# Merged branch outputs of a hybrid mixer: three of its four weight slots handled as pairs of chunks

## The chip, the cores and the metric

The kernel runs on one core of a Trainium2 chip, in one launch. The metric is the device time of an execution in microseconds (us), lower is better. The engines are named as in the profile: PE is TensorE's matmuls and PEld its weight loads, DVE is VectorE, ACT ScalarE, POOL GpSimd, and SP the engine whose queue issues nearly all weight transfers.

## The reference

Two blocks follow each other, each two layers deep, on a sequence of 256 positions with 1024 channels, all in float32. The change touches the mixer of block 1 only, and there the place where the outputs of three attentions are turned into one merged value. Cut to that:

```python
# o_fox: 6 heads x 64 = 384 wide; o_dsa and o_sb: 5 heads x 64 = 320 wide
g = jax.nn.sigmoid(gates.reshape(b, s, N_BRANCH, D_MODEL))
merged = g[:, :, 0] * (o_fox @ w_fox_out) + g[:, :, 1] * (o_dsa @ w_dsa_out) + g[:, :, 2] * (o_sb @ w_sb_out)
return merged @ w_out
```

The widths 384 and 320 matter: 384 rows of a contraction fill the 128 rows of the array three times, 320 fill it two and a half times. So each of the branches dsa and sb ends with a product of only 64 rows, half of the array.

## The kernel before

Everything is held transposed: channels lie on the 128 partitions and the 256 positions (S) along the free axis. The merged value `hsT` has eight chunks (C = 8) of 128 channels each. For every chunk `m` PE makes three products, each in a PSUM bank of its own:

- fox: three matmuls with 128 rows (line 1267),
- dsa and sb: two matmuls with 128 rows each (line 1274), and then one with 64 rows each (line 1276). The last parts of both share one chunk of `oT` and of the weights: dsa in partitions 0 to 63, sb in 64 to 127. Both half-array matmuls of a chunk stand behind all of its full ones.

Each matmul in float32 is two matmul instructions in the trace. So a chunk is 6 + 8 instructions on the full array and 4 on halves. Where L1276 starts, PE changes from the full array to half arrays, and where the next L1267 (or L1307) starts it changes back.

Banks come from a queue of eight (`free`, line 698): a matmul that opens a bank waits until the bank's last use has been read. The weights of two chunks lie in one of four ring slots, `view`; SP fills a slot again when `proj_done` says that its six products are done. Behind the four slots of the branches it loads the four slots of `w_out`.

DVE reads the banks. For each chunk (lines 2948 to 2971) it multiplies the three banks by their gates into `a4[:, 0..2]` (three instructions of 128x256), adds twice, with a drain ahead of each sum, and the second sum is `hsT[:, m]`. Then it makes the differences that the next products take, kept in `merged_t`: one instruction (t1) for chunks 0 to 3, three (t2, t3, t4) for chunks 4 to 7. After chunks 2 and 4 it also calls `make_sums`, four instructions of 128x512 on a slot of `w_out`. All of them are issued from the helper lines 2313 (`tt`), so the trace shows them under L2313 and they are told apart by their tiles: `a<-gates,bank` is a multiplication by a gate, `a<-a` the first sum, `work<-a` the second, `b<-work` or `b<-work,b` t1 or t2, `e<-...` t3 and t4, `arena<-...` `make_sums`.

Behind the branches stand the products of `w_out` (line 1307), a scheme of seven block products for each of four pairs of columns `q`. For `q = 0` they wait for DVE at two places: before the first product for `hsT` of chunks 0 to 6 (`operand_ready`, line 1291), and before the product `s2, t2`, the third that is begun anew, for t2 of chunk 7 (`t_ready`, line 1303).

POOL works at the start of this stretch on the inputs of the memory attention (lines 2131 to 2136): four instructions of 128x512 that read and write SBUF.

The mixer of block 1 runs twice (two layers), so all this happens twice in an execution, near 420 to 453 us and near 1156 to 1190 us.

Of the kernel before, what the change touches and what calls it, by code (L numbers as in the profile page):

```python
# [8 lines left out]
ALU = mybir.AluOpType  # L9
# [5 lines left out]
S = 256  # L15
T = S // P
C = D // P
DEPTH = 2
HD = 64
# [152 lines left out]
def build(nc, io, out, plan, found):  # L172
    const_at, _ = constants()
    n_const = sum(w for _, w in const_at.values())
    ctx = ExitStack()
    with ctx:
        ctx.enter_context(nc.allow_non_contiguous_dma(reason="a few broadcast vectors"))

        def sb(name, shape, dt=F32):
            return ctx.enter_context(nc.sbuf_tensor(name, shape, dt))  # L180
# [12 lines left out]
        gates = sb("gates", [P, 24, S])  # L193
# [8 lines left out]
        a4 = sb("a4", [P, 4, S])  # L202
# [14 lines left out]
        class Carve:  # L217
# [3 lines left out]
            def __call__(self, *dims):  # L221
# [21 lines left out]
        hsT = cw(C, S)  # L243
# [9 lines left out]
        oT = ca(C, S)  # L253
# [63 lines left out]
        sem = {name: ctx.enter_context(nc.semaphore(name)) for name in (  # L317
            [f"weights_in{r}" for r in range(RING)]
            + ["ident_in", "x_in0", "x_in1", "consts_in",
               "gains_in", "rows1_in", "rows2_in", "bcast_in",  # L320
               "positions_in", "mem_in",
               "down_used",
               "acc_done",
               "up_done",
               "proj_done",
# [37 lines left out]
        def seen(engine, kind):  # L363
            i = seen_at.get((engine, kind), 0)
            seen_at[engine, kind] = i + 1
            return bank[where[kind][i]]
# [17 lines left out]

        GATES_A, GATES_C = [GATES[9:11]], [GATES[11:12]]
        GATE_PAIRS, GATES_D = [GATES[a:a + 2] for a in range(12, 22, 2)], [GATES[22:24]]
        GATE_PLACES = ("xg", "gates", "xg", "scores", "xg")
        DEST1 = dict(fq=fqT, fk=fkT, iq=iqT, ik=ikT, dq=dqT, dk=dkT, sq=sqT, sk=skT, dsq=dqT, dsk=dkT,
                     gate=gates)
# [76 lines left out]
        def blocks_up(r):  # L466

            w = ring[r][:, :].rearrange("p (c n) -> p c n", n=S)
            return w[:, 0:4, 0:P], w[:, 4:8, 0:P], w[:, 0:4, P:S], w[:, 4:8, P:S]
# [6 lines left out]
        def sums_of(i, n_, js, place=sums):  # L476

            return [place[i % 3][:, k, 0:js * n_].rearrange("p (j n) -> p j n", n=n_) for k in range(4)]
# [214 lines left out]
        def _(pe):  # L693
            n = Counts()
# [3 lines left out]
            def free(kind, releaser="dve_released"):  # L698
                last = banks.oldest()
                if last:  # L700
                    pe.wait_ge(sem[last[0]], last[1])
                return bank[banks.take(kind, releaser)]
# [178 lines left out]
            def gate_pairs(count):  # L881
                b11, b12, b21, b22 = hT[:, 0:4, 0:P], hT[:, 0:4, P:S], hT[:, 4:8, 0:P], hT[:, 4:8, P:S]
                t1, t2, t3, t4 = merged_t
                for _ in range(count):
# [3 lines left out]
                    a11, a12, a21, a22 = blocks_up(slots.r)  # L888
                    s1, s2, s3, s4 = sums_of(0, P, 4, [gate_places[GATE_PLACES[q % len(GATE_PLACES)]]])
                    x_, y_ = ((free("gate_last") for _ in range(2)) if q % len(GATE_PLACES) == len(GATE_PLACES) - 1  # L890
                              else (free("gate_pair", "act_released") for _ in range(2)))
                    if q % len(GATE_PLACES) == 0:
                        pe.wait_ge(sem["gate_turned"], n("gate_turned"))
# [286 lines left out]
            def attention1():  # L1180
# [12 lines left out]
                for h in range(N_SB):  # L1193
                    b = free("attn_done")
# [8 lines left out]
                for i in range(3):  # L1203
                    b = free("attn_done")
# [5 lines left out]
                for t in range(T):  # L1210
                    w = P * (t + 1)
# [8 lines left out]
                for t in range(T):  # L1220
                    w = P * (t + 1)
# [9 lines left out]
                for i in range(N_FOX // 2):  # L1231
                    pe.wait_ge(sem["act_released"], kept + 2 * i + 2)
                    b = free("attn_done", "act_released")
# [5 lines left out]
                for t in range(T):  # L1239
                    w = P * (t + 1)  # L1240
# [9 lines left out]
                for i in range(3):  # L1250
                    pe.wait_ge(sem["act_released"], kept + min(2 * i + 2, N_DSA))
                    b = free("attn_done")
# [3 lines left out]
                        .then_inc(sem["attn_done"], 1)  # L1256
                outputs_kept = banks.released()
                banks.first((5, 6, 7))
                for m in range(C):
                    if m % 2 == 0:  # L1260
                        view, loaded = slots.next(10)
                        view = view.rearrange("p (m k n) -> p m k n", m=2, k=C)
                        pe.wait_ge(*loaded)
                    w = view[:, m % 2, :, :]
                    b = free("proj_done")
                    for k in range(3):
                        mm = pe.matmul(b[:, 0:S], w[:, k, :], oT[:, k, :], start=(k == 0), stop=(k == 2))  # L1267
                    mm.then_inc(sem["proj_done"], 1)
                    if m == 0:
                        pe.wait_ge(sem["dve_released"], outputs_kept)  # L1270
                    two = [free("proj_done") for _ in range(2)]
                    for b, own in zip(two, ((3, 4), (5, 6))):
                        for k in own:
                            pe.matmul(b[:, 0:S], w[:, k, :], oT[:, k, :], start=(k == own[0]), stop=False)  # L1274
                    for b, p0 in zip(two, (0, HD)):
                        pe.matmul(b[:, 0:S], w[p0:p0 + HD, 7, :], oT[p0:p0 + HD, 7, :], start=False, stop=True)\  # L1276
                          .then_inc(sem["proj_done"], 1)
                merged = n.value("operand_ready")
                b11, b12, b21, b22 = hsT[:, 0:4, 0:P], hsT[:, 0:4, P:S], hsT[:, 4:8, 0:P], hsT[:, 4:8, P:S]
# [3 lines left out]
                for q in range(4):  # L1283
# [13 lines left out]
                    for a, b_, out_, snap, steps, ends in (  # L1297
# [8 lines left out]
                        for c in steps:  # L1306
                            mm = pe.matmul(out_, a[:, c, :], b_[:, c, :], start=(snap == 0 and c == 0), stop=(c == 3),  # L1307
                                           skip_group_check=True)
# [285 lines left out]
            b = free("attn_done")  # L1594
# [39 lines left out]
            b = free("norm_done")  # L1634
# [455 lines left out]
        def _(pool):  # L2090
# [59 lines left out]
            def gate_sums(l, q):  # L2150
# [7 lines left out]
                a11, a12, a21, a22 = blocks_up(r)  # L2158
                s1, s2, s3, s4 = sums_of(0, P, 4, [gate_places[GATE_PLACES[q]]])
                pool.tensor_tensor(s1, a21, a22, ALU.add)  # L2160
# [143 lines left out]
        def _(v):  # L2304
            n = Counts()
# [6 lines left out]
            def tt(out_, a, b, op):  # L2312
                return v.tensor_tensor(out_, a, b, op)  # L2313
# [147 lines left out]
            def make_sums():  # L2461

                i = made[0]
                made[0] += 1
                loaded, _, (r, js, place) = sum_slots[i]
                if i >= 3:
                    v.wait_ge(sem[sum_slots[i - 3][1][0]], sum_slots[i - 3][1][1])
                v.wait_ge(sem[loaded[0]], loaded[1])
                a11, a12, a21, a22 = blocks_up(r) if js is None else blocks_down(r, js)
                s1, s2, s3, s4 = sums_of(i, P, 4, place) if js is None else sums_of(i, S, js, place)  # L2470
                tt(s1, a21, a22, ALU.add)
                tt(s3, a11, a21, ALU.subtract)
                v.drain()
                tt(s2, s1, a11, ALU.subtract)
                v.drain()
                tt(s4, a12, s2, ALU.subtract).then_inc(sem["sums_made"], 1)
# [351 lines left out]
            def mixer1(l):  # L2828
# [42 lines left out]
                for t in range(T):  # L2871
                    w = P * (t + 1)
                    for g in sharing(N_FOX):
                        v.wait_ge(sem["attn_done"], n("attn_done"))
                        b = seen("dve", "attn_done")
# [7 lines left out]
                for t in range(T):  # L2883
                    w = P * (t + 1)
                    for g in sharing(N_IDX):
                        v.wait_ge(sem["attn_done"], n("attn_done"))
                        b = seen("dve", "attn_done")[:, :].rearrange("p (h k) -> p h k", h=2)
# [9 lines left out]
                for t in range(T):  # L2897
                    w = P * (t + 1)
                    less_max(sc[:, t, :, 0:w], t, N_FOX, w)
                    v.drain()  # L2900
                for t in range(T):
                    w = P * (t + 1)
# [19 lines left out]
                for t in range(T):  # L2922
                    w = P * (t + 1)
                    for g in sharing(N_DSA):
                        v.wait_ge(sem["attn_done"], n("attn_done"))
                        b = seen("dve", "attn_done")[:, :].rearrange("p (h k) -> p h k", h=2)
                        k = len(g)
# [4 lines left out]
                for t in range(T):  # L2932
                    w = P * (t + 1)
# [3 lines left out]
                for t in range(T):  # L2937
                    w = P * (t + 1)
# [6 lines left out]
                outputs(lambda i: oT[:, (3, 4, 7)[i], :], 3, (0, HD))  # L2945
                v.drain().then_inc(sem["weighed"], 1)
                v.wait_ge(sem["gates_ready"], n("gates_ready"))
                for m in range(C):
                    for k in range(3):
                        v.wait_ge(sem["proj_done"], n("proj_done"))  # L2950
                        tt(a4[:, k, :], gates[:, C * k + m, :], seen("dve", "proj_done")[:, 0:S], ALU.mult)\
                            .then_inc(sem["dve_released"], 1)
                    v.drain()
                    tt(a4[:, 0, :], a4[:, 0, :], a4[:, 1, :], ALU.add)
                    v.drain()
                    tt(hsT[:, m, :], a4[:, 0, :], a4[:, 2, :], ALU.add).then_inc(sem["operand_ready"], 1)
                    v.drain()
                    t1, t2, t3, t4 = (t_[:, m % 4, :] for t_ in merged_t)
                    if m < 4:
                        tt(t1, hsT[:, m, P:S], hsT[:, m, 0:P], ALU.subtract)  # L2960
                    else:
                        ins = tt(t2, hsT[:, m, P:S], t1, ALU.subtract)
                        if m == C - 1:
                            ins.then_inc(sem["t_ready"], 1)
                        tt(t3, hsT[:, m, P:S], hsT[:, m - 4, P:S], ALU.subtract)
                        v.drain()
                        ins = tt(t4, hsT[:, m, 0:P], t2, ALU.subtract)
                        if m == C - 1:
                            ins.then_inc(sem["t_ready"], 1)
                    if m in (2, 4):  # L2970
                        make_sums()

            def out1(gained):

# [387 lines left out]
```

## Time and profile before

| | |
|---|---|
| median of 3 executions | 2167.17 us (2167.09 to 2169.62) |
| span of the profiled execution | 2164.6 us |
| PE busy | 2155.3 us (100%) |
| DVE busy | 1461.5 us (68%) |
| ACT busy | 590.6 us (27%) |
| POOL busy | 414.4 us (19%) |
| matmul instructions | 17380 |

The span runs from the first to the last instruction of one profiled execution. The timed executions also hold what lies around it: their median is 2.6 us above this span. PE is busy in all of the span on the average, since its matmuls overlap and their ends are modelled. A busy PE is therefore not a PE at its peak, and stalls of a few tenths of a microsecond show only in the starts of the instructions, which is where this document reads them. A time such as 423.85 is counted from the span's start. Where a row says `x6`, six instructions of one kind are merged into it: the start is that of the first and the duration reaches to the end of the last.

### The profile page before, as it was taken

The page shows a single profiled execution, that of the slowest core. Times are in us where ns is not written, and L with a number is a line of the kernel's source. Part 1 is how long each engine was busy: PE and PEld are TensorE (multiplying, and loading weights), DVE is VectorE, ACT ScalarE, POOL GpSimd, SP SyncE. Part 2 cuts the span into 40 slices and gives each one's busy share as a digit, 9 for nine tenths or more (in the row PEclk, how much of TensorE's full clock was granted, in tenths as well). Part 3 has the DMA queues.
Part 4 walks back from the last instruction along what each step waited for, and adds up shares of the span by engine and source line. Part 5 has one row for each costly group of instructions (what it writes and reads, how often), then busy time and mean ns, then how long its engine had stood idle before and what let it go on. Part 6 is the DMA issues. An engine that isn't in the chain of part 4 may idle for free.

```text
span 2164.6 us, 43396 instructions
## 1 busy us (share of the span) xinstructions
PE 2155.3 (100%) x17380; PEld 2068.6 (96%) x17380; DVE 1461.5 (68%) x3075; ACT 590.6 (27%) x1584; POOL 414.4 (19%) x586
## 2 busy tenths in 40 slices
PE   9999999999999999999999999999999999999998
PEld 9999999899999999999998999999989999889998
DVE  6775856786666566568477766665758774768775
ACT  2210233512121022004433222201425520434530
POOL 1110003600111011100153001101214431313440
PEclk9999999999999999999999999999999999999999
DMA  9556654443665566466544445555636646637653
GB/s 256 167 164 179 164 138 127 137 148 118 183 167 160 172 166 168 164 170 164 146 118 129 164 131 163 165 181 141 183 99 174 171 157 166 176 98 180 164 164 109
DMA packets 571602, 340.35 MB, mean 157 GB/s; under 512 B 45333, under 2 KB 567433, under 8 KB 571401
## 3 DMA queue, kind: packets, MB, share of 16 engines
q1 hardware_dynamic: 566736, 335.46, 54.9%
q8 instruction: 137, 2.24, 0.4%
q10 hardware_dynamic: 4392, 1.08, 0.2%
q0 software_dynamic: 272, 1.05, 0.1%
q14 instruction: 65, 0.52, 0.1%
HBM read 336.49 MB, written 1.05 MB: 156 GB/s over the span
## 4 chain that ended last, share of the span: by engine, by line
PE 85%; issue 8%; POOLq 3%; POOL 2%; DVE 1%; DVEq 0%; ACT 0%; ACTq 0%
PE bank L1031 39%; PE bank L1109 16%; PE bank L714 9%; PE bank L782 4%; PE bank L723 3%; PE bank L899 3%; PE bank L1307 2%; PE bank L1274 1%; PE bank L1267 1%; POOLq L2218 1%; POOL arena L2220 1%; PE bank L1156 1%; PE bank L1456 1%; POOLq L2236 1%; PE bank L1276 0%
## 5 line engine op out<-in xcount | busy, mean ns | idle before, releaser
L1031 PE MATMUL bank<-work,arena 128*128 128x128 f32 x3000 | 376.2, 275 | 0.1
L1031 PEld LDWEIGHTS bank<-work,arena 128*128 128x128 f32 x3000 | 355.2, 192 | 0.3 <-ACT dmask L1893 0.3
L2313 DVE TENSOR_TENSOR arena<-ring 128x512 f32<-128x512 f32 (+1 forms) x410 | 281.7, 728 | 97.4 <-PE bank L1109 76.3
L1031 PE MATMUL bank<-hT,ring 128*128 128x128 f32 x2352 | 310.8, 275 | 0.1
L1031 PEld LDWEIGHTS bank<-hT,ring 128*128 128x128 f32 x2352 | 286.6, 192 | 1.1 <-DVE work L2313 0.7
L1109 PE MATMUL bank<-gates,arena 128*128 128x128 f32 x1584 | 216.1, 275 | 0.0
L1109 PEld LDWEIGHTS bank<-gates,arena 128*128 128x128 f32 x1584 | 196.2, 192 | 0.0
L1031 PE MATMUL bank<-work,ring 128*128 128x128 f32 x1240 | 163.1, 275 | 0.0
L1663 ACT ACTIVATE hT<-xT 128x512 f32<-128x512 f32 x48 | 30.1, 629 | 466.1 <-DVE xT L2316 440.0
L2313 DVE TENSOR_TENSOR arena<-arena,ring 128x512 f32<-128x512 f32 (+1 forms) x205 | 141.6, 691 | 15.7 <-issue 0.4
L2313 DVE TENSOR_TENSOR arena<-ring,arena 128x512 f32<-128x512 f32 (+1 forms) x205 | 140.6, 686 | 15.6 <-issue 0.4
L714 PE MATMUL bank<-xg,ring 128*128 128x256 f32 x672 | 150.7, 380 | 0.0
L1031 PEld LDWEIGHTS bank<-work,ring 128*128 128x128 f32 x1240 | 150.6, 192 | 0.0
L2095 POOL TENSOR_TENSOR small<-small 128x2 f32<-128x2 f32 x17 | 13.8, 813 | 704.5 <-DVE small L2310 682.2
L714 PEld LDWEIGHTS bank<-xg,ring 128*128 128x128 f32 x672 | 125.4, 190 | 16.6 <-DVE xg L2309 0.8
L1109 PE MATMUL bank<-work,ring 128*128 128x128 f32 x1056 | 138.5, 275 | 0.0
L1031 PE MATMUL bank<-hT,arena 128*128 128x128 f32 x1000 | 132.1, 275 | 0.0
L1109 PEld LDWEIGHTS bank<-work,ring 128*128 128x128 f32 x1056 | 128.0, 192 | 0.0
L2118 POOL TENSOR_TENSOR gates<-work 128x128 f32<-128x128 f32 x66 | 34.3, 520 | 459.8 <-DVE work L2313 459.8
L1031 PEld LDWEIGHTS bank<-hT,arena 128*128 128x128 f32 x1000 | 121.7, 192 | 0.0
L714 PE MATMUL bank<-hT,ring 128*128 128x256 f32 x544 | 121.0, 381 | 0.0
L714 PEld LDWEIGHTS bank<-hT,ring 128*128 128x128 f32 x544 | 102.3, 190 | 15.7 <-issue 1.7
(466 smaller groups left out, 3558.1 us busy)
## 6 DMA issues: line engine op xcount, KB each, us to landing
ring<-in_ffn_w_gu SPq DMA_DIRECT2D x174, 512.0 KB, 5.2
ring<-in_w_in SPq DMA_DIRECT2D x126, 512.0 KB, 5.1
ring<-in_ffn_w_down SPq DMA_DIRECT2D x112, 512.0 KB, 4.5
ring<-in_ffn_w_up SPq DMA_DIRECT2D x84, 512.0 KB, 5.3
ring<-in_w_out SPq DMA_DIRECT2D x16, 1024.0 KB, 5.1
ring<-in_ca_w_kv SPq DMA_DIRECT2D x8, 1024.0 KB, 5.4
ring<-in_ffn_w_down SPq DMA_DIRECT2D x24, 256.0 KB, 2.9
ring<-in_w_in SPq DMA_DIRECT2D x20, 256.0 KB, 4.1
```

The source lines that it names most:

```text
L714: mm = pe.matmul(b[0:width, 0:S], view[:, c, a:a + width], src[:, c, :], start=(k == 0), stop=(k == C - 1))
L723: mm = pe.matmul(b[:, 0:width], src[:, c, t * P:(t + 1) * P], view[:, c, 0:width], start=(c == 0), stop=(c == C - 1))
L782: return pe.matmul(acc(m), view[0:r, k % 2, m * P:(m + 1) * P], self.src[0:r, self.order[k], :], start=(k == 0 and m % 2 == 0), stop=(k == ...
L899: mm = pe.matmul(out_, a[:, c, :], b_[:, c, :], start=(c == 0), stop=(c == 3))
L1031: mm = pe.matmul(out_, a[:, c, :], b_[:, c, :], start=(start and c == 0), stop=(c == 3), skip_group_check=True)
L1109: mm = pe.matmul(bank[4 * half + where_][:, S * part + P * m:S * part + P * (m + 1)], stat[name][:, k, P * m:P * (m + 1)], moving, start=( ...
L1156: mm = pe.matmul(b[p0:p0 + HD, S - w:S], v, pt[:, a:a + w], start=(k == 0), stop=(k == len(parts) - 1), skip_group_check=True)
L1267: mm = pe.matmul(b[:, 0:S], w[:, k, :], oT[:, k, :], start=(k == 0), stop=(k == 2))
L1307: mm = pe.matmul(out_, a[:, c, :], b_[:, c, :], start=(snap == 0 and c == 0), stop=(c == 3), skip_group_check=True)
L1663: ins = act.activation(hT[:, 2 * k:2 * k + 2, :], xT[:, 2 * k:2 * k + 2, :], ACT.Square)
L2118: pool.tensor_tensor(t1, b12, b11, ALU.subtract)
L2313: return v.tensor_tensor(out_, a, b, op)
```

## The change

The eight chunks are no longer handled one by one but in five groups, (0, 1), (2, 3), (4, 5), (6) and (7). For a group of two PE makes the fox products of both chunks, then the full matmuls of dsa and sb of both, and then the four half-array products of the pair in one stretch. DVE follows the new order of the banks: both fox products first (the second one into `a4[:, 3]`), then for each chunk dsa, sb and the merging of that chunk. The number of matmuls, of DVE instructions, of drains and of transfers is the same. `make_sums` still stands behind chunks 2 and 4, and the groups (6) and (7) run as before.

```diff
+        BRANCH_TILES = ((0, 1), (2, 3), (4, 5), (6,), (7,))
...
-                for m in range(C):
-                    if m % 2 == 0:
+                for ms_ in BRANCH_TILES:
+                    if ms_[0] % 2 == 0:
                         view, loaded = slots.next(10)
                         view = view.rearrange("p (m k n) -> p m k n", m=2, k=C)
                         pe.wait_ge(*loaded)
-                    w = view[:, m % 2, :, :]
-                    b = free("proj_done")
-                    for k in range(3):
-                        mm = pe.matmul(b[:, 0:S], w[:, k, :], oT[:, k, :], start=(k == 0), stop=(k == 2))
-                    mm.then_inc(sem["proj_done"], 1)
-                    if m == 0:
+                    for m in ms_:
+                        b = free("proj_done")
+                        for k in range(3):
+                            mm = pe.matmul(b[:, 0:S], view[:, m % 2, k, :], oT[:, k, :], start=(k == 0), stop=(k == 2))
+                        mm.then_inc(sem["proj_done"], 1)
+                    if ms_[0] == 0:
                         pe.wait_ge(sem["dve_released"], outputs_kept)
-                    two = [free("proj_done") for _ in range(2)]
-                    for b, own in zip(two, ((3, 4), (5, 6))):
-                        for k in own:
-                            pe.matmul(b[:, 0:S], w[:, k, :], oT[:, k, :], start=(k == own[0]), stop=False)
-                    for b, p0 in zip(two, (0, HD)):
-                        pe.matmul(b[:, 0:S], w[p0:p0 + HD, 7, :], oT[p0:p0 + HD, 7, :], start=False, stop=True)\
+                    half_rows = []
+                    for m in ms_:
+                        for own, p0 in (((3, 4), 0), ((5, 6), HD)):
+                            b = free("proj_done")
+                            for k in own:
+                                pe.matmul(b[:, 0:S], view[:, m % 2, k, :], oT[:, k, :], start=(k == own[0]), stop=False)
+                            half_rows.append((b, m, p0))
+                    for b, m, p0 in half_rows:
+                        pe.matmul(b[:, 0:S], view[p0:p0 + HD, m % 2, 7, :], oT[p0:p0 + HD, 7, :], start=False, stop=True)\
                           .then_inc(sem["proj_done"], 1)
...
-                for m in range(C):
-                    for k in range(3):
-                        v.wait_ge(sem["proj_done"], n("proj_done"))
-                        tt(a4[:, k, :], gates[:, C * k + m, :], seen("dve", "proj_done")[:, 0:S], ALU.mult)\
-                            .then_inc(sem["dve_released"], 1)
-                    v.drain()
-                    tt(a4[:, 0, :], a4[:, 0, :], a4[:, 1, :], ALU.add)
-                    v.drain()
-                    tt(hsT[:, m, :], a4[:, 0, :], a4[:, 2, :], ALU.add).then_inc(sem["operand_ready"], 1)
+                def merge(m, fox):
+                    v.drain()
+                    tt(a4[:, 1, :], fox, a4[:, 1, :], ALU.add)
+                    v.drain()
+                    tt(hsT[:, m, :], a4[:, 1, :], a4[:, 2, :], ALU.add).then_inc(sem["operand_ready"], 1)
                     v.drain()
...
+                def gated(k, m, dst):
+                    v.wait_ge(sem["proj_done"], n("proj_done"))
+                    tt(dst, gates[:, C * k + m, :], seen("dve", "proj_done")[:, 0:S], ALU.mult)\
+                        .then_inc(sem["dve_released"], 1)
+
+                for ms_ in BRANCH_TILES:
+                    for m in ms_:
+                        gated(0, m, (a4[:, 0, :], a4[:, 3, :])[m - ms_[0]])
+                    for m in ms_:
+                        for k in (1, 2):
+                            gated(k, m, a4[:, k, :])
+                        merge(m, (a4[:, 0, :], a4[:, 3, :])[m - ms_[0]])
```

## Rows read from the trace of the kernel before

**Rows 1.** The page: busy time by engine, and TensorE's granted clock in tenths
```profile
PE 2155.3 (100%) x17380; PEld 2068.6 (96%) x17380; DVE 1461.5 (68%) x3075; ACT 590.6 (27%) x1584; POOL 414.4 (19%) x586
...
PEclk9999999999999999999999999999999999999999
```
**Rows 2.** Waits, 423 to 453.2 us: who for whom, total, times, longest
```profile
PEld bank L1276 <- issue: 2.7, 8, 0.3
PEld bank L1267 <- issue: 2.3, 7, 0.3
DVE a L2313 <- PE bank L1276: 1.9, 1, 1.9
```
**Rows 3.** Timeline of PE, 419.9 to 428 us: start, duration, instructions
```profile
423.21 0.70 PE L1276 MATMUL bank<-arena,ring 64*128 64x256 f32 x4
423.85 1.56 PE L1267 MATMUL bank<-arena,ring 128*128 128x256 f32 x6
425.25 1.89 PE L1274 MATMUL bank<-arena,ring 128*128 128x256 f32 x8
427.06 0.70 PE L1276 MATMUL bank<-arena,ring 64*128 64x256 f32 x4
```
**Rows 4.** The same view, 359.5 to 364.3 us: a longer stretch on half arrays
```profile
361.77 0.60 PE L1214 MATMUL bank<-arena 64*128 64x256 f32 x4
362.20 0.60 PE L1177 MATMUL bank<-dmask,consts 64*128 64x256 f32 x4
```
**Rows 5.** Timeline of DVE, 418.8 to 457 us
```profile
423.95 0.75 DVE L2313 TENSOR_TENSOR a<-gates,bank 128x256 f32<-128x256 f32 x2 [1.86 <-PE bank L1276]
...
431.35 1.08 DVE L2313 TENSOR_TENSOR a<-gates,bank 128x256 f32<-128x256 f32 x3
...
433.74 1.29 DVE L2313 TENSOR_TENSOR arena<-ring 128x512 f32<-128x512 f32 x2
...
436.48 1.08 DVE L2313 TENSOR_TENSOR a<-gates,bank 128x256 f32<-128x256 f32 x3
...
438.87 1.23 DVE L2313 TENSOR_TENSOR a<-gates,bank 128x256 f32<-128x256 f32 x3
...
447.70 1.08 DVE L2313 TENSOR_TENSOR a<-gates,bank 128x256 f32<-128x256 f32 x3
...
450.67 1.08 DVE L2313 TENSOR_TENSOR a<-gates,bank 128x256 f32<-128x256 f32 x3
...
452.86 0.29 DVE L2313 TENSOR_TENSOR b<-work,b 128x128 f32<-128x128 f32 x1
```
**Rows 6.** Timeline of all engines, 436 to 460 us: PE behind the branches
```profile
450.81 1.16 PE L1307 MATMUL bank<-work,ring 128*128 128x128 f32 x8
...
452.70 0.61 PE L1307 MATMUL bank<-work,ring 128*128 128x128 f32 x4
...
453.20 1.16 PE L1307 MATMUL bank<-b,arena 128*128 128x128 f32 x8
```
**Rows 7.** The same view, second layer, 1153 to 1200 us
```profile
1189.20 0.29 DVE L2313 TENSOR_TENSOR b<-work,b 128x128 f32<-128x128 f32 x1
...
1189.55 1.16 PE L1307 MATMUL bank<-b,arena 128*128 128x128 f32 x8
```
**Rows 8.** DVE and POOL side by side, 418 to 436 us
```profile
423.57 1.27 POOL L2131 TENSOR_TENSOR work<-work 128x512 f32<-128x512 f32 x1 [6.86 <-ACT work L2016]
...
424.80 1.55 DVE L2313 TENSOR_TENSOR a<-a 128x256 f32<-128x256 f32 x1
...
427.62 1.27 POOL L2136 TENSOR_TENSOR work<-work 128x512 f32<-128x512 f32 x1
...
432.52 0.43 DVE L2313 TENSOR_TENSOR a<-a 128x256 f32<-128x256 f32 x1
```
**Rows 9.** The SP queue, 427 to 429 us: the first slot of w_out
```profile
427.83 0.37 SPq L512 DMA_DIRECT2D ring<-in_w_out  x1
```
**Rows 10.** DMA issues, 420 to 460 us: KB each, median us to landing
```profile
ring<-in_w_out SPq DMA_DIRECT2D x4, 1024.0 KB, 5.1
```
**Rows 11.** Waits of PE's weight loads in the whole span
```profile
PEld bank L906 <- ACT work L1820: 1.7, 2, 1.0
PEld bank L1579 <- DVEq L3293: 1.2, 1, 1.2
```

## The prediction

> **What bounds the kernel now.** I read the busy times first: PE is busy in all of the span, DVE in 68%, and TensorE's granted clock is full in every slice [rows 1]. By that page alone a change that takes time from PE should help. So I went to the stretch that is changed and read its waits: between 423 and 453.2 us DVE waits for PE once, for 1.9 us, at the first chunk, and PE shows only its own short gaps of 0.3 us at L1276 and L1267, where it changes between the full array and halves [rows 2]. The rest has to be read from the starts. PE makes a chunk every 3.85 us (427.06 less 423.21) [rows 3]. DVE multiplies, sums and differences a chunk in 2.39 us (436.48 to 438.87) while only t1 is made, in 2.97 us (447.70 to 450.67) from chunk 4 on, and each of the two `make_sums` takes it 2.74 us (433.74 to 436.48) [rows 5]. At the front DVE has spare time; from chunk 4 on it has none: chunk 4's three multiplications take 1.23 us and not the usual 1.08, a last wait of 0.15 us for PE, and from there DVE runs without a pause to t2 of chunk 7, which starts at 452.86 and takes 0.29 us [rows 5]. PE begins the products of `w_out` at 450.81, spends two and a half of them, and its next product begins at 453.20, 0.05 us after t2 has ended at 453.15; the four instructions ahead began at 452.70, so it came some 0.1 to 0.2 us too early and waited [rows 6]. The second layer ends alike: t2 ends at 1189.49, PE's product begins at 1189.55 [rows 7]. So the wait that ends last here is PE's for t2. PE's time in the branches is worth something only as far as it lets DVE begin earlier.
>
> **What the pairs give PE.** In an unbroken stretch on half arrays four instructions take 0.43 us (361.77 to 362.20), two at a time, so 0.216 us for 256 columns [rows 4]. A chunk has 14 full instructions and two such steps on halves, 16 x 0.216 = 3.46 us; the period is 3.85, so one change to halves and back costs 0.39 us [rows 3, 4]. A pair costs 32 x 0.216 + 0.39 = 7.30 us and not 7.70. Three pairs in each of two layers save 6 x 0.39 = 2.3 us of PE.
>
> The row shows a cost at each change, and the Trainium skill states its cause, TensorEngine Tiling (Array Packing), Key Properties: changing the tiling mode drains the TensorE, while changing only the tile doesn't. By that rule alone the change is a gain; what it would be worth is the first rival below.
>
> **What the pairs cost DVE.** dsa and sb of a group's first chunk now come only when the whole pair is through its full matmuls. In the first group the halves begin 14 full instructions later, at 423.21 + 3.02 = 426.23, in the second 7.30 later, at 433.53, in the third at 440.83. DVE reads such a bank 0.74 us after the halves begin (423.21 to 423.95) [rows 3, 5], so at 426.97, 434.27 and 441.57. Until then it can only do the fox products, 0.33 us each (1.08 less 0.75) [rows 5]. Without its fox product a chunk costs DVE 2.06 us up to chunk 3, 2.64 from chunk 4 on.
>
> First group: from 426.97, two chunks and the fox products of 2 and 3 are 4.78 us, done at 431.75. Before, DVE took 5.0 us for chunk 0 behind 423.95 in place of 2.06, because its sums stood beside POOL's (the first sum took 1.55 us, a later one 0.43) [rows 5, 8]. POOL's last of these instructions ends at 428.89 [rows 8], so at most 1.3 us of this is left, and even all 2.95 would only bring 434.70. DVE is ready near 433 and waits for 434.27: neither this gain nor the first group's delay counts any more.
>
> From 434.27 on DVE has: chunk 2 2.06, `make_sums` 2.74, chunk 3 2.06, fox of 4 and 5 0.66, chunk 4 2.64, `make_sums` 2.74, chunk 5 2.64, chunk 6 2.97, and to the start of t2 of chunk 7 2.19 (450.67 to 452.86), together 20.70. At chunk 4 it stands at 441.79, behind PE's 441.57, and it never waits again. t2 starts at 454.97 where it started at 452.86: **2.1 us later**. In plain words, the old order gave DVE chunk 2 early enough to have its `make_sums` behind it when chunk 4 came; now DVE is idle for over 1 us ahead of chunk 2 and pays for it at the end.
>
> **What PE waits for then.** PE is through the branches at 450.81 - 3 x 0.39 = 449.64. DVE begins chunk 6 at 449.81 (the sum above without its last two terms) and has its `hsT` about 2.1 us later, just ahead of where its t2 begins, at 451.9; so PE stands 2.3 us. The two and a half products (450.81 to 453.20 less the wait, 2.24 us) then end near 454.15, and PE stands again until t2's end, 455.26. It goes on at 455.31 for 453.20 before. Behind it DVE and PE both run 2.1 us later in the same order, so nothing is given back. The other work that the change moves is covered: the fox product of a second chunk takes a bank early, but no bank is asked for that DVE hasn't read (the closest, for chunk 5's dsa at 438.9, was read at 434.7); the order of the eight banks is unchanged. SP's slots come free when a pair is done, 0.4 us or more earlier than now; the first slot of `w_out` was asked for at 427.83 and takes 5.1 us [rows 9, 10], and DVE wants it at 436.3, no longer at 433.74.
>
> **Sum.** 2 layers x 2.1 = +4.2 us: a span of 2168.8 for 2164.6. The timed median stands 2.6 us above that span, so 2167.2 + 4.2 = **2171.4 us**, 0.19% more. The one operation that the trace doesn't show is a stretch of eight instructions on halves behind full ones. Bounds: the second four cost 0.43 (as in rows 4) or, if the change were paid again, 0.83; the latter makes DVE's entry at chunk 2 0.4 later, 0.8 in both layers. A gain beyond rows 4 is excluded, since two halves at a time is what the array has. I take 0.43. DVE's durations repeat within 0.01 us, but a chunk's sums could meet something that I don't see; 0.3 us a layer either way covers it.
>
> **Rivals.** (1) PE's time is what counts: the busy times speak for it [rows 1], and the time would be 2167.2 - 2.3 = 2164.8. Against it stands the place at 453.20, where PE waits for t2 already. It needs DVE to get through its chain 3 us faster than its rows add up to. 6%. That is also what the cited rule alone would give.
> (2) The delay is real but partly given back, because something behind the branches (the slots of `w_out`, the memory attention's inputs) had PE waiting for it at a fixed time. One layer's worth would give 2169.3. I found no such wait of PE. 7%.
> (3) Slower: the change of arrays isn't saved, the long stretch pays it again. DVE then enters chunk 2 at 434.67 and the end moves 2.5 us a layer: 2172.2, above by 0.23%. That decides as soon as the halves' stretch lasts 0.3 us longer than 1.07. 12%.
> (4) Slower: the clock. PE now stands 2.3 and 1.1 us with 2.2 us of work between them. The longest waits of PE in the trace are 1.0 and 1.2 us, and the granted clock stayed at 2.4 GHz through them [rows 1, 11]. If it fell to 1.2 GHz, the 2.2 us of work would take 4.5 (1.1 of it beyond the second pause) and the 4.3 us of the rest of q = 0 would take twice as long: up to 5.4 us a layer, 2182.2 with both, 2176.8 with one. 5%. The Trainium skill, TensorE: Matmul & The Clock Gate, section on HAM oscillation, warns that pauses in a stream of matmuls let the gate fall back; no row here shows that for pauses of this size.
>
> **Chances.** The forecast has the remaining 70%. This measurement can tell about 0.2% from no change, 4.3 us, and 4.2 lies at that edge: I give 40 of the 70 to within 0.2%, 30 to slower. With (1) and (2) on the side of no change and (3) and (4) slower: same 0.53, slower 0.46 (of (3) a little may fall short), faster 0.01. The range leaves out (1), (4) and part of (2): 2169.2 to 2173.0.
>
> **What would show it.** In the changed trace: a pair's period of 7.3 us on PE; DVE idle for 1 to 1.3 us ahead of chunk 2, waiting for L1276's successor; no idle time of DVE behind it; the first `w_out` product 2.3 us behind the last half-array product; and t2 of chunk 7 starting 2.1 us later behind the first fox matmul than now. It is wrong if PE shows no new wait ahead of L1307, or if DVE waits for PE again at chunk 4 or 6.

## The result

The changed kernel takes 2172.39 us (median of 11 executions, 2171.79 to 2172.96), the kernel before 2167.26 (11 executions, 2166.84 to 2169.62). That is 5.1 us more, a ratio of 1.0023 with a 95% interval of 1.0015 to 1.0031: slower, a little beyond what this measurement can tell from no change. Beside the experiments below, the kernel before took 2167.4 to 2167.7.

The page of the changed kernel shows nearly nothing of it (span, busy time by engine, and the chain that ended last by engine). Busy times and matmul counts are those of before; only DVE's share in the chain that ended last has risen, from 1% to 3%, and PE's fallen from 85% to 83%.

```profile
span 2170.5 us, 43382 instructions
PE 2155.7 (99%) x17380; PEld 2071.8 (95%) x17380; DVE 1458.4 (67%) x3075; ACT 590.9 (27%) x1584; POOL 414.2 (19%) x586
PE 83%; issue 8%; DVE 3%; POOLq 3%; POOL 2%; DVEq 1%; ACT 0%; ACTq 0%
```

The stretch itself shows all of it. The waits of the first layer's stretch in the changed kernel, from 421 to 457 us (who for whom, total, times, longest):

```profile
DVE a L2317 <- PE bank L1280: 5.1, 2, 3.7
...
PE bank L1311 <- DVE work L2317: 2.4, 1, 2.4
DVE a L2317 <- PE bank L1268: 2.0, 2, 1.1
PEld bank L1280 <- issue: 1.7, 5, 0.3
PEld bank L1268 <- issue: 1.5, 5, 0.3
...
PEld bank L1311 <- DVE b L2317: 0.3, 1, 0.3
```

Lines have moved: L1268 and L1277 make the full products, L1280 the halves, L1311 the products of `w_out`, L2317 is DVE's helper. The gaps of 0.3 us, 8 ahead of halves and 7 behind them in [rows 2], are now 5 and 4; the fifth at L1268 stands ahead of the first fox matmul, which the window of [rows 2] leaves out. That is what the change means them to be. What is new is that DVE waits for halves twice, where it did once, and that PE waits 2.4 us for DVE's `work<-a`, the sum that makes `hsT`. PE's timeline of the same kernel, 419.5 to 462 us:

```profile
421.00 2.86 PE L1268 MATMUL bank<-arena,ring 128*128 128x256 f32 x12
...
427.24 1.14 PE L1280 MATMUL bank<-arena,ring 64*128 64x256 f32 x8
428.31 2.86 PE L1268 MATMUL bank<-arena,ring 128*128 128x256 f32 x12
...
434.55 1.14 PE L1280 MATMUL bank<-arena,ring 64*128 64x256 f32 x8
...
449.99 0.70 PE L1280 MATMUL bank<-arena,ring 64*128 64x256 f32 x4
453.06 1.13 PE L1311 MATMUL bank<-work,ring 128*128 128x128 f32 x8 [2.37 <-DVE work L2317]
454.03 1.47 PE L1311 MATMUL bank<-b,arena 128*128 128x128 f32 x8
455.29 1.06 PE L1311 MATMUL bank<-work,ring 128*128 128x128 f32 x4
456.32 1.91 PE L1311 MATMUL bank<-b,arena 128*128 128x128 f32 x8
458.07 1.06 PE L1311 MATMUL bank<-work,arena 128*128 128x128 f32 x8
```

A pair takes 434.55 - 427.24 = 7.31 us for 2 x 3.85 before [rows 3]. And DVE's timeline, where the second group's dsa product is waited for and the chain to t2 begins:

```profile
433.05 0.74 DVE L2317 TENSOR_TENSOR a<-gates,bank 128x256 f32<-128x256 f32 x2
435.28 0.75 DVE L2317 TENSOR_TENSOR a<-gates,bank 128x256 f32<-128x256 f32 x2 [1.49 <-PE bank L1280]
...
442.15 1.41 DVE L2317 TENSOR_TENSOR a<-gates,bank 128x256 f32<-128x256 f32 x4
...
453.79 1.08 DVE L2317 TENSOR_TENSOR a<-gates,bank 128x256 f32<-128x256 f32 x3
...
455.98 0.29 DVE L2317 TENSOR_TENSOR b<-work,b 128x128 f32<-128x128 f32 x1
```

DVE stands 1.49 us ahead of chunk 2 and never again; t2 of chunk 7 starts at 455.98 and PE's product that needs it at 456.32. To compare kernels whose stretch begins at different times, everything below is counted from the first fox matmul of the stretch in the profiled execution (419.99 and 1156.36 us before). The columns are worked out from the starts of single instructions: of t2 of chunk 7 on DVE; of the first `w_out` matmul; of the third product begun anew, which needs t2; and of the last `w_out` matmul. Two numbers in a cell are the two layers, where they differ by more than 0.03.

| kernel | t2 starts | first w_out | product with t2 | last w_out | time, us | before beside it |
|---|---|---|---|---|---|---|
| before | 32.86 | 30.81 | 33.20 | 56.71 | 2167.26 | |
| the change | 34.98 | 32.06 | 35.32 | 59.58 / 58.83 | 2172.39 | 2167.26 |
| the change again | 34.95 | 32.05 | 35.30 | 58.81 | 2172.09 | 2167.40 |
| filled | 34.97 | 31.97 | 35.32 | 58.83 | 2171.90 | 2167.69 |
| pair45 | 35.53 | 32.63 | 35.88 / 36.24 | 59.39 / 59.96 | 2173.52 | 2167.63 |
| pair01 | 33.38 | 30.47 | 33.73 | 57.24 | 2168.44 | 2167.63 |
| before_lean | 32.77 | 30.81 | 33.15 | 56.63 | 2166.68 | 2167.69 |
| after_lean | 32.61 | 29.70 | 32.96 | 56.47 | 2166.01 | 2167.69 |
| sums17 | 32.00 | 29.62 | 32.35 | 56.54 | 2167.34 | 2167.63 |
| before_sums27 | 32.78 | 30.81 | 33.15 | 57.32 | 2168.44 | 2167.63 |
| moved | 32.00 | 29.62 | 32.35 | 55.86 | 2167.80 | 2167.40 |
| moved_two | 31.98 | 30.02 | 32.35 | 55.83 | 2167.57 | 2167.40 |
| before_moved | 32.77 | 30.81 | 33.15 | 56.63 | 2169.25 | 2167.40 |

The change moves t2 by 34.98 - 32.86 = 2.12 us in either layer, and the end of the stretch by the same 2.12 us in the second layer, but by 2.87 in the first. The profiled span is 5.9 us longer; 1.0 us of that stands ahead of the stretch already (it begins at 421.00 for 419.99) and arises in the first 12 us, where nothing was changed. The other kernels here show 0.2 to 0.9 us there, so it isn't the change's: the one profiled execution of the kernel before was a short one. Over all executions the median span of the changed kernel is 2170.3 us, and that of the kernel before, taken beside the experiments, 2165.3 to 2165.6.

### The profile page after: what moved, and what is told of

Its sections match the earlier page's. It is cut to its first block, busy times and chain, and to the rows that moved or that the text cites. A ratio compares the mean times of both kernels' runs of the same rounds, so it can differ in the third digit from the quotient of the medians.

```text
span 2170.5 us, 43382 instructions
## 1 busy us (share of the span) xinstructions
PE 2155.7 (99%) x17380; PEld 2071.8 (95%) x17380; DVE 1458.4 (67%) x3075; ACT 590.9 (27%) x1584; POOL 414.2 (19%) x586
## 4 chain that ended last, share of the span: by engine, by line
PE 83%; issue 8%; DVE 3%; POOLq 3%; POOL 2%; DVEq 1%; ACT 0%; ACTq 0%
PE bank L1032 39%; PE bank L1110 16%; PE bank L715 9%; PE bank L783 4%; PE bank L724 3%; PE bank L900 3%; PE bank L1311 2%; POOLq L2222 1%; POOL arena L2224 1%; PE bank L1277 1%; PE bank L1157 1%; DVE arena L2320 1%; PE bank L1460 1%; DVE arena L2317 1%; DVE a L2317 1%
## 5 line engine op out<-in xcount | busy, mean ns | idle before, releaser
L2317 DVE TENSOR_TENSOR arena<-ring 128x512 f32<-128x512 f32 (+1 forms) x410 | 282.0, 728 | 97.0 <-PE bank L1110 79.3
L2317 DVE TENSOR_TENSOR arena<-arena,ring 128x512 f32<-128x512 f32 (+1 forms) x205 | 141.6, 691 | 15.7 <-issue 0.4
L2317 DVE TENSOR_TENSOR arena<-ring,arena 128x512 f32<-128x512 f32 (+1 forms) x205 | 140.0, 683 | 15.6 <-issue 0.4
```

## Experiments

### Does each pair cost its share, or does the last late bank decide?

pair45 has one pair only, chunks 4 and 5.

```diff
-        BRANCH_TILES = ((0, 1), (2, 3), (4, 5), (6,), (7,))
+        BRANCH_TILES = ((0,), (1,), (2,), (3,), (4, 5), (6,), (7,))
```

> The change with one pair only, chunks 4 and 5; all other chunks run one by one. Theory (DVE's chain from the first late bank on sets the end, a pair delays the bank that DVE would take next, and only the latest such entry counts): DVE enters chunk 4 about 3.0 us later than before, where it has no spare time, and t2 of chunk 7 comes 2.7 us later in each layer. With nothing for a slower clock that is 2167.3 + 5.4 = 2172.7, as slow as the three pairs or slower. Rival A (each pair costs its share): a third of the change's 5.1 us, 2169.0. Rival B (PE's time counts): 2 x 0.39 us faster, 2166.5. If TensorE's clock falls in the new pause, up to 1 us a layer more.

Measured: 2173.52 us (2172.78 to 2173.83), 5.9 above before, ratio 1.0028 (1.0017 to 1.0038). One pair costs as much as three; a third of the change's cost, or a gain, is out. The timeline of DVE in pair45, first layer:

```profile
439.21 0.74 DVE L2317 TENSOR_TENSOR a<-gates,bank 128x256 f32<-128x256 f32 x2
442.73 0.75 DVE L2317 TENSOR_TENSOR a<-gates,bank 128x256 f32<-128x256 f32 x2 [2.78 <-PE bank L1280]
```

It has done both fox products and stands 2.78 us until the pair's halves come. t2 comes 2.67 us later than before, as the chain from chunk 4 gives it. Two layers of that are 5.3 us; in the profiled execution TensorE's clock fell in the second layer as well and added 0.57 (see below).

pair01 has the first pair only, where DVE has time to spare.

```diff
-        BRANCH_TILES = ((0, 1), (2, 3), (4, 5), (6,), (7,))
+        BRANCH_TILES = ((0, 1), (2,), (3,), (4,), (5,), (6,), (7,))
```

> The change with one pair only, chunks 0 and 1, where DVE has spare time. Theory: the delay of the first banks is mostly made good before chunk 4, partly because DVE's sums no longer stand beside POOL's four instructions; t2 of chunk 7 comes 0.4 us earlier (nothing of POOL's in the way) to 0.5 us later (POOL's last instruction in the way) in each layer: 2166.5 to 2168.3, within 0.1% of before. Rival A (each pair costs its share): 2169.0. In the trace DVE should wait for PE no more at chunk 2.

Measured: 2168.44 us (2168.13 to 2168.80), 0.8 above before, ratio 1.0005 (0.9996 to 1.0014): no difference that can be told. In the trace t2 comes 0.52 us later, at the upper end of what was expected. The timeline of DVE and POOL in pair01, first layer, shows what is left of the delay by POOL: the last of POOL's four instructions (its own row is the second here) still stands beside the first sum.

```profile
427.37 0.75 DVE L2317 TENSOR_TENSOR a<-gates,bank 128x256 f32<-128x256 f32 x2 [3.66 <-PE bank L1280]
...
428.03 1.27 POOL L2140 TENSOR_TENSOR work<-work 128x512 f32<-128x512 f32 x1
428.57 1.01 DVE L2317 TENSOR_TENSOR a<-a 128x256 f32<-128x256 f32 x1 [0.45 <-issue]
...
429.66 0.43 DVE L2317 TENSOR_TENSOR work<-a 128x256 f32<-128x256 f32 x1
```

0.45 us of standing and a sum of 1.01 in place of 0.43: 1.0 us lost, where the kernel before lost 2.95 [rows 5, 8]. So the same edit costs 0.5 us a layer at the front and 2.7 at chunk 4. It isn't the pair that has a price but its place. The pair (2, 3) wasn't run alone; that the change's own 2.1 us begin there is read from DVE's wait of 1.49 us ahead of chunk 2 and from its running without a wait behind it.

### Is PE's saving real, and who takes it?

before_lean and after_lean are the two kernels with the same DVE work left out: of the two `make_sums` in the branches only the last instruction remains, so the products of `w_out` are made with wrong sums.

```diff
-                tt(s1, a21, a22, ALU.add)
-                tt(s3, a11, a21, ALU.subtract)
-                v.drain()
-                tt(s2, s1, a11, ALU.subtract)
-                v.drain()
+                if not lean:
+                    tt(s1, a21, a22, ALU.add)
+                    tt(s3, a11, a21, ALU.subtract)
+                    v.drain()
+                    tt(s2, s1, a11, ALU.subtract)
+                    v.drain()
...
                     if m in (2, 4):
-                        make_sums()
+                        make_sums(lean=True)
```

> The kernel before, with the first three of the four DVE instructions of the two make_sums inside the branches left out (2.1 us of DVE each; the products of w_out then use wrong sums). DVE has time to spare at chunk 7. Theory: PE alone sets the end, only its wait of 0.1 to 0.15 us a layer for t2 goes: 2167.0 (2166.8 to 2167.3). If DVE's chain bounded the kernel before by more than that, it would be up to 4.3 us a layer faster.

> The changed kernel with the same three instructions left out of the same two make_sums. Theory: PE's saving of 0.39 us a pair shows at last, since DVE no longer ends late: 1.17 us a layer below before_lean less a rest of up to 0.3 us a layer (t2 of chunk 7 is nearly on PE's heels): 2.0 us below before_lean on the same chip, 2165.0 (2164.6 to 2165.6), while it is 5.1 us above when the instructions are there. Rival (the long stretch on half arrays or the longer life of banks costs PE something): after_lean not below before_lean.

Measured: 2166.68 us (2165.93 to 2167.01) and 2166.01 (2165.41 to 2166.65). With 4.3 us of DVE's work a layer gone the kernel before ends its stretch only 0.08 us earlier: PE and DVE were balanced. The changed kernel, 5.1 us above before with that work, is 0.7 below before_lean without it. By the time alone that 0.7 can't be told from nothing; in the table the stretch of after_lean is 56.63 - 56.47 = 0.16 us shorter in each layer. PE reaches `w_out` at 29.70 for 30.81: the 1.1 us that three pairs save are there. But the forecast of 2.0 us between the two was too high; PE still stands for t2, and DVE for the last pair, as its timeline in after_lean shows:

```profile
439.91 0.74 DVE L2317 TENSOR_TENSOR a<-gates,bank 128x256 f32<-128x256 f32 x2
442.48 0.75 DVE L2317 TENSOR_TENSOR a<-gates,bank 128x256 f32<-128x256 f32 x2 [1.82 <-PE bank L1280]
...
445.12 0.69 DVE L2317 TENSOR_TENSOR arena<-ring,arena 128x512 f32<-128x512 f32 x1
```

The chain now begins at chunk 4, and the one instruction left of `make_sums`, 0.6 us, stands in it, which I hadn't counted. That before_lean is 1.0 us faster than before (ratio 0.9994, 0.9985 to 1.0003, so perhaps not at all), for 0.16 in its stretches, I can't explain; the rest lies elsewhere in the kernel and stays open.

### The 0.9 us beyond the forecast

filled is the changed kernel with needless matmuls in PE's two pauses, into banks that DVE has read.

```diff
                     if q == 0:
+                        pe.wait_ge(sem["dve_released"], branches_read - 5)
+                        for _ in range(3):
+                            pe.matmul(bank[7][:, 0:S], oT[:, 0, 0:P], oT[:, 0, :], start=True, stop=True)
                         pe.wait_ge(sem["operand_ready"], merged + 7)
...
+                        if q == 0 and snap == 1:
+                            pe.wait_ge(sem["dve_released"], branches_read)
+                            for _ in range(2):
+                                pe.matmul(bank[4][:, 0:S], oT[:, 0, 0:P], oT[:, 0, :], start=True, stop=True)
```

> The changed kernel with five needless matmuls of 256 columns in PE's two new pauses: three ahead of the wait for hsT, two ahead of the wait for t2, all into banks that DVE has read; they end before the waits do. Theory (clock): in the changed kernel the granted clock fell to 1.2 GHz for about 3.4 us in the first layer, which moved the next products by 0.75 us and more. With the pauses filled the clock stays at 2.4 GHz: 0.7 to 0.9 us faster than the change, 2171.5 (2167.3 + 4.2). Rival (the 0.9 us beyond the forecast has another cause): 2172.4, or more by what the added matmuls delay.

Measured: 2171.90 us (2171.05 to 2172.36), with before at 2167.69 on that chip: 4.2 above it, 0.5 below the change, which is less than these medians can tell apart. What it is to be compared with are the changed kernel's busy times in three stretches (from:to, length, then PE, PEld, DVE, ACT, POOL, granted clock, DMA share, GB/s):

```profile
453.00:454.40 1.40, 1.34 (x12) 1.37 (x13) 1.32 (x5) 0.17 (x1) 0.00 (x0) 1.00 1.08 376
454.40:457.90 3.50, 3.50 (x18) 3.23 (x17) 3.17 (x9) 0.38 (x2) 0.00 (x0) 0.52 0.19 67
457.90:460.00 2.10, 2.10 (x21) 2.10 (x20) 1.95 (x6) 0.28 (x1) 0.00 (x0) 0.99 0.00 0
```

From 454.4 to 457.9 the granted clock was 0.52, that is 1.2 GHz, after PE had stood for 2.4 us and worked for 1.4. The product with t2 took 1.75 us to the start of the next (456.32 to 458.07), where the second layer, at the full clock, took 0.99 (1195.64 to 1196.63):

```profile
1194.24 0.61 PE L1311 MATMUL bank<-work,ring 128*128 128x128 f32 x4
1195.64 1.16 PE L1311 MATMUL bank<-b,arena 128*128 128x128 f32 x8 [0.79 <-DVE b L2317]
1196.63 1.06 PE L1311 MATMUL bank<-work,arena 128*128 128x128 f32 x8
```

That is the 0.76 us by which the first layer ends later. In filled the same stretch of both layers has:

```profile
450.00:458.00 8.00, 7.25 (x52) 6.26 (x51) 7.26 (x20) 0.83 (x3) 0.00 (x0) 1.00 0.38 131
1189.00:1197.00 8.00, 7.68 (x55) 6.77 (x56) 7.19 (x20) 0.83 (x3) 0.00 (x0) 1.00 0.41 131
```

and both layers end at 58.83. But the clock doesn't fall each time: in the change's second layer it didn't, and not in either layer of its repetition.

> The changed kernel again, for its profile: the times relative to the first fox matmul should repeat to 0.05 us (t2 of chunk 7 at 34.98), and the last w_out matmul comes at 58.83 in a layer whose clock stays at 2.4 GHz and 0.5 to 1 us later in one in which it falls. Whether it falls, and in which layer, need not repeat. Time: 2172.4.

Measured: 2172.09 us (2171.53 to 2172.92), and its profiled execution, with a full clock in both layers, took 2171.53, the shortest of them. The one with a fall took 2172.54. Of this 1.0 us, 0.8 lies ahead of the first stretch (421.00 for 420.17), so what a fall costs can't be read from the two times; it is the 0.76 us inside the stretch. In pair45 the clock fell too, in the second layer, and cost 0.57 us (59.96 for 59.39). The spread between executions tells nothing of falls: it is 1.2 us in the changed kernel's 11 executions and 1.6 in the 29 of the kernel before that stand beside pair45.

The mean clock over a whole execution, 0.997 to 0.999, is too coarse to say of one execution whether the clock fell; every profiled execution also ends with 2 to 7 us at 1.2 GHz, which enter it. Over many executions it does say something: it was 0.998 or less in 17 of 21 executions of the changed kernel and in 6 of 7 of pair45, against 1 of 11 of filled and 12 of 89 of the kernel before. So falls are probably common with the two pauses and rare with the pauses filled. What they are worth in the median isn't settled: 5.1 and 4.7 us above before for the change and 4.2 for filled have intervals of 1.7 to 2 us either way, which overlap.

### Can the order of DVE's work give PE's saving back?

sums17 is the change with its two `make_sums` at other chunks. before_sums27 is the control without pairs; its `make_sums` stand behind chunks 2 and 7, so the place of the first differs too.

```diff
-                    if m in (2, 4):
+                    if m in (1, 7):
                         make_sums()
```

> The changed kernel with all three pairs, but the two make_sums stand behind chunks 1 and 7 in place of 2 and 4: the first fills the time in which DVE waits for chunk 2, the second leaves the chain ahead of t2. Theory: PE reaches the products of w_out 1.2 us earlier than in the kernel before and waits for t2 only about 0.4 us, so each layer ends 0.85 us earlier than before: 2167.3 - 1.7 = 2165.6, and 6.8 us below the change. If the sums behind chunk 7 are late for the second products of w_out, or DVE's delay is paid behind them, up to 2.7 us a layer come back: 2171. Rival (the pairs themselves cost time on PE, whatever DVE does): stays near 2172.

> The kernel before with its second make_sums behind chunk 7 in place of 4, no pairs. Control for sums17: PE's own 30.8 us of branches bound it then, so only the 0.1 us wait for t2 goes: 2167.1 (2166.9 to 2167.3). If moving the sums alone were the gain of sums17, this kernel would show it too (2165.6). If the sums are late behind chunk 7, it is slower than before, by the same amount as sums17 suffers.

Measured: 2167.34 us (2166.90 to 2167.92; ratio 1.0000, 0.9991 to 1.0008) and 2168.44 (2168.13 to 2169.86). With the sums out of the way the pairs no longer cost anything: 5.0 us below the change. The product with t2 comes at 32.35, 0.85 ahead of before, as expected. The time expected of sums17, 2165.6, was 1.7 us too low all the same: both kernels lose 0.7 us between there and the last `w_out` matmul, at the same place. ACT's timeline in sums17, 450 to 470 us:

```profile
459.46 0.28 ACT L1682 ACTIVATE topw<-bank 128x128 f32<-128x128 f32 x1 [0.62 <-PE bank L1311]
461.23 0.63 ACT L1667 ACTIVATE hT<-xT 128x512 f32<-128x512 f32 x1 [1.49 <-DVEq L3009]
461.77 0.26 ACT L1682 ACTIVATE topw<-bank 128x128 f32<-128x128 f32 x1
```

and PE's:

```profile
462.08 1.16 PE L1311 MATMUL bank<-e,arena 128*128 128x128 f32 x8 [0.42 <-ACT topw L1682]
```

ACT's squaring waits for DVE's x work, which the sums behind chunk 7 have made late, and the copy that PE waits for (`topw<-bank`) is queued behind it. So I had DVE do the x work first in two steps of `w_out`. That is moved; moved_two is moved without its third pair, and before_moved is the kernel before with the second `make_sums` behind chunk 7 and the same new order in `w_out`:

```diff
                     lo, hi = ([xT[:, 2 * q + j, P * t:P * (t + 1)] for t in range(T)] for j in range(2))
-                    make_sums()
+                    if q > 1:
+                        make_sums()
...
                     n("snapped", 4)
+                    if q <= 1:
+                        make_sums()
                     if q:
                         add_squares(q - 1)
```

> sums17 (three pairs, make_sums behind chunks 1 and 7), and behind it, in the first two of the four w_out steps, DVE does its x work first and the make_sums of a later step after it. In sums17 the last w_out matmul came 56.54 us behind the first fox matmul, though its third new product came 0.85 us earlier than before: PE lost 0.7 us to a copy by ACT that stood behind a squaring, which waited for DVE's x work, late by the make_sums ahead of it. Theory: with the x work first that 0.7 us goes, the last w_out matmul comes at 55.9 us for 56.71 before, 1.7 us in both layers: 2165.9 for 2167.6, and 6.5 below the change. Rival (the DVE work is only moved on and PE waits for it later, at the sums of the third or fourth step): 2167.3 as sums17.

> As moved, with pairs (0, 1) and (2, 3) only; chunks 4 to 7 one by one. PE's branches take 0.39 us longer, DVE enters chunk 4 early. Theory: both kernels end the stretch by DVE's chain to t2 of chunk 7, so the same time as moved within 0.2 us: 2165.9. If pairs still cost something once DVE's sums are placed well, the third one shows here.

> The kernel before with its second make_sums behind chunk 7 and the same order in the first two w_out steps as in moved: all that moved has but the pairs. Theory: PE's own branches bound it, so it gains only the 0.06 us a layer that PE waited for t2: 2167.5, 1.6 us above moved. If it is as fast as moved, the pairs bring nothing and the order of DVE's work is all.

Measured: moved 2167.80 us (2167.32 to 2168.46), moved_two 2167.57 (2167.19 to 2168.47), before_moved 2169.25 (2168.64 to 2169.82), before 2167.40. In the stretch it went as expected: the last `w_out` matmul of moved comes at 55.86, 0.85 us ahead of before, and of before_moved at 56.63. But the time wasn't gained. Among moved's waits, 420 to 560 us, is one of PE's weight loads that the kernel before doesn't have:

```profile
PEld bank L1032 <- ACT dmask L2032: 1.1, 1, 1.1
```

It stands at the start of the memory attention, in moved and in before_moved alike: ACT's copy is again queued behind a squaring that waits for DVE. By the starts of the matmuls around it, against those of before, it costs moved 1.2 us in the first layer and 0.9 in the second, and before_moved the same: with the 0.85 us gained in each of moved's stretches that makes the 0.4 us by which moved is slower than before, a difference that the times alone can't tell from none. The rival (the DVE work is only moved on) was right of the whole, wrong of the place. What the pairs are worth is the difference of the two kernels that have the same order of DVE's work but for the first `make_sums`: 2169.25 - 2167.80 = 1.45 us, 0.7 a layer for 0.77 in the table. The times alone don't carry that much; the table does. In sums17 against before_sums27 it is 1.1. moved_two shows that the third pair is worth nothing.

None of these beats the kernel before: the fastest whole kernel, sums17, is level with it.

## Why the prediction was right, and where it was off

**What bounds it.** The wait of PE for t2 at 453.20, and not the 68% of DVE's busy time, decided the case. Right: in before_lean 4.3 us less of DVE's work a layer gives 0.08 us, in the change 2.1 us more delay gives 2.1 us.

**PE's saving.** A pair was forecast at 7.30 us, 0.39 less than two single chunks, and measured at 7.31. The stretch of eight instructions on halves costs 0.43 more than one of four (427.24 to 428.31 is 1.07 us). Rival 3, the change of arrays paid again, is out. The Trainium skill's rule (TensorEngine Tiling (Array Packing), Key Properties), that a change of the tiling mode drains TensorE, agrees with the trace as far as it goes: a pair pays the 0.39 us once and not twice. That the time would follow it, rival 1, fell.

**DVE's chain.** 20.70 us from chunk 2's dsa to t2: 455.98 - 435.28 = 20.70. Entry at chunk 2: forecast 14.28 us behind the first fox matmul, measured 435.28 - 421.00 = 14.28. The step +2.1 us a layer was right to 0.02. The wait before chunk 2 was 1.49 us; I had said 1 to 1.3, since less of POOL's work was in the way than I allowed for.

**PE's waits.** 2.3 and 1.1 us forecast, 2.4 and 1.0 measured by the starts (second layer; the row gives 0.79 of the 1.0 as idle).

**The time.** The sum gives 2167.26 + 4.24 = 2171.5. The change itself stands 5.1 above before, its repetition 4.7, and filled, whose clock stayed up in its profiled execution, 4.2. The likeliest cause of the rest is rival 4, with its mechanism right and its price wrong, but the times don't prove it. I took the clock to stay low through the rest of q = 0, up to 5.4 us a layer; it was low for 3.4 us, which is 1.7 us of work lost, and 0.9 of that was lost ahead of t2's product, where PE would have waited anyway, so that it cost 0.76. As a rival with its own time, 2182 or 2177, it was out, and as a small term of the likeliest case it was missing: with 0.76 in one layer the sum is 2172.3.

The span was forecast at 2168.8 and came out at 2170.5 and 2169.4. The span it started from, 2164.6, was a short one, with 2.6 us around it where the changed kernel had 2.0. The forecast of the time didn't suffer from that, since it was made as a difference from the measured median.

**Not given back.** Right: in the second layer t2, its product and the last `w_out` matmul are all later by the same 2.12 us, and rival 2 is out.

## What to carry to other kernels

Where two engines are balanced, as PE and DVE are here, an edit that saves time on one and delivers its results in larger portions costs what the other then stands idle, counted from the last portion that it has to wait for; in the placements tried here the number of portions didn't matter, their place did. So look for the last wait of the receiver, not at its busy share, and put the receiver's independent work into the new idle time together with the edit. And follow such work to the end: moved behind the critical point it came back as 0.7 to 1.2 us a layer through a third engine's queue.

## What was not expected of the hardware

The granted clock fell to 1.2 GHz for 3.4 us, after PE had stood for 2.4 us and worked for 1.4, in one of four layers seen of the same kernel, and cost 0.76 us. The Trainium skill, TensorE: Matmul & The Clock Gate, section on HAM oscillation, warns of pauses in a stream of matmuls; that one layer agrees, and the other three show that the same pause can pass without a fall. In filled, with five added matmuls in the pauses, the clock stayed up in both layers and t2 and its product came at the same times. That the matmuls kept it up is likely by the mean clocks above, but two layers don't show it.

A sum on DVE with both inputs in SBUF, beside POOL's instruction, stretched from 0.43 to 1.01 us (pair01) or 1.34 (the change, second layer); gate products with one input in a bank, at the same time, kept their 0.33 us spacing.
